# RWKV receptance projection in two halves of the contraction, one ahead of the output products

### What does this kernel compute?

```python
def rwkv7_time_mix(p, prev, wkv0, lw):        # p = h @ w_in, the RWKV columns
    shifted = jnp.concatenate([prev[:, None], pf[:, :-1]], axis=1)
    xm = pf + (shifted - pf) * lw['mu_shift']
    r, k, v, xw, xa, xg = split_cols(xm, [B_WIDTH] * 3 + [DECAY_LORA, AAA_LORA, GATE_LORA])
...
    def step(S, inp):
        r_t, w_t, k_t, v_t, kk_t, a_t = inp
        sa = jnp.einsum('bhij,bhj->bhi', S, -kk_t)
        S = (S * w_t[:, :, None, :] + sa[..., None] * (kk_t * a_t)[:, :, None, :]
             + v_t[..., None] * k_t[:, :, None, :])
        return S, jnp.einsum('bhij,bhj->bhi', S, r_t)
...
    S_last, ys = lax.scan(step, wkv0.astype(jnp.float32), xs)
...
    out = (yn + bonus.reshape(Bn, T, B_WIDTH)) * gate
```

### What was edited?

The projection is issued as two functions. `proj_r_begin` takes the waits of `proj_r` and the first four contraction steps, and is called ahead of `outputs_a`. `proj_r_end` takes the other four and the signal, and is called where `proj_r` was. The products, their bank and their accumulation are the same. Between the two halves other products write other banks.

```diff
--- before.py
+++ after.py
@@ -1297,7 +1297,12 @@
                     pass
                 proj(e, 12 + k, E0 if k == 2 else E1, "Pl", e)
 
-            def proj_r(e):
+            def proj_r_part(e, part):
+                for kc in range(part * 4, part * 4 + 4):
+                    ins = mm(pb[E0][:, :], Ws[:, kc, e % 4 * 128:e % 4 * 128 + 128], hc[e // 4 % 2][:, kc, :], kc == 0, kc == 7)
+                return ins
+
+            def proj_r_begin(e):
                 if not 0 <= e < NU:
                     return
                 chunk_ready(e)
@@ -1307,7 +1312,12 @@
                     pe.wait_ge(*DA.to("VtE", e - 5))
                 elif e >= 1:
                     pe.wait_ge(*DA.to("alT", e - 1))
-                proj(e, e % 4, E0, "Pr", e)
+                proj_r_part(e, 0)
+
+            def proj_r_end(e):
+                if not 0 <= e < NU:
+                    return
+                proj_r_part(e, 1).then_inc(*DP.by("Pr", e))
 
             def proj_k(e):
                 if not 0 <= e < NU:
@@ -1697,6 +1707,7 @@
                 norm_sum(t - 1)
                 step_L(t - 5, 4)
                 step_NW(t - 5, 4)
+                proj_r_begin(t)
                 outputs_a(t - 6)
                 norm_rows(t - 1)
                 rhs(t - 5, 0)
@@ -1705,7 +1716,7 @@
                 step_NW(t - 5, 5)
                 low_proj(t, 1)
                 low_proj(t, 0)
-                proj_r(t)
+                proj_r_end(t)
                 step_NW(t - 5, 6)
                 lower(t - 4)
```

### What does the profiler show before the change?

One profiled execution on the slowest core, in us unless ns is written; L12 is line 12 of the kernel. 1 busy time (PEld: TensorE's weight loads), 2 busy tenths in 40 slices (PEclk: granted clock), 3 DMA queues, 4 the chain that ended last, 5 costly groups with the idle time before them and its releaser, 6 DMA issues.

```text
span 2362.8 us, 64229 instructions; the slowest of 8 cores (2337.9 to 2362.8 us)
## 1 busy us (share of the span) xinstructions
PE 2060.6 (87%) x22996; PEld 1200.4 (51%) x23179; DVE 1274.1 (54%) x2111; ACT 980.9 (42%) x2243; POOL 620.6 (26%) x804
## 2 busy tenths in 40 slices
PE   2799999888478899898999997769999999999998
PEld 1455444443235666566656665535444455555443
DVE  3475665787456777677777875424334422222222
ACT  5466566555235665556556553301122321111111
POOL 0244222343222443444344442200101021111000
PEclk9999999999778998899999996659899999999999
DMA  9822513531210001341010006332333265454132
GB/s 234 184 106 105 118 47 63 134 103 47 73 35 24 27 10 33 38 66 32 23 30 16 18 10 124 80 67 55 107 113 76 83 110 58 54 55 53 63 108 89
DMA packets 152178, 169.69 MB, mean 72 GB/s; under 512 B 74524, under 2 KB 120220, under 8 KB 151232
## 3 DMA queue, kind: packets, MB, share of 16 engines
q1 hardware_dynamic: 66848, 122.27, 15.8%
q0 software_dynamic: 85024, 43.29, 15.0%
HBM read 157.95 MB, written 50.88 MB: 88 GB/s over the span
## 4 chain that ended last, share of the span: by engine, by line
PE 65%; DVE 14%; issue 9%; ACT 5%; POOL 3%; DMA 2%; DVEq 1%; SPq 0%; ACTq 0%; POOLq 0%
PE ps L1261 25%; PE ps L2681 13%; PE ps L2559 8%; PE ps L2724 7%; PE ps L477 4%; DVE t_nr L750 3%; PE ps L2544 2%; POOL t_kb L707 2%; ACT t_Pq L639 2%; DMA t_Axst<-x 1%; PE ps L2328 1%; DVE t_t2k L736 1%; DVE t_oq L787 1%; DVE t_t1k L735 1%; PE ps L1649 1%
## 5 line engine op out<-in xcount | busy, mean ns | idle before, releaser
L1261 PE MATMUL ps<-t_hc,t_Wr 128*128 128x512 bf16 (+1 forms) x804 | 197.9, 391 | 26.9 <-DMA t_bo<-bo 12.5
L477 PE MATMUL ps<-t_W,t_hT 128*128 128x512 bf16 x736 | 181.5, 395 | 12.5 <-issue 5.2
L2783 DVE TENSOR_TENSOR t_actT<-t_sgl,ps 128x410 bf16<-128x410 f32 (+1 forms) x110 | 64.1, 583 | 232.0 <-PE ps L2681 232.0
L2681 PE MATMUL ps<-t_hF,t_WG 128*128 128x410 bf16 (+1 forms) x880 | 170.9, 336 | 0.0
L2681 PE MATMUL ps<-t_hF,t_WU 128*128 128x410 bf16 (+1 forms) x880 | 170.9, 336 | 0.0
L639 ACT ACTIVATE t_Pq<-ps,t_nm 128x256 bf16<-128x256 f32 (+1 forms) x384 | 158.6, 442 | 22.1 <-DVE t_mx L758 14.6
L2724 PE MATMUL ps<-t_Wd,t_actT 128*128 128x512 bf16 (+1 forms) x733 | 160.7, 379 | 0.9 <-issue 0.2
L648 ACT COPY t_Pk<-ps 128x1024 bf16<-128x1024 bf16 (+1 forms) x96 | 82.5, 859 | 178.6 <-PE ps L526 178.6
L2733 ACT ACTIVATE t_sgl<-ps 128x410 f32<-128x410 f32 (+1 forms) x110 | 56.3, 512 | 238.3 <-PE ps L2681 238.3
L1261 PEld LDWEIGHTS ps<-t_hc,t_Wr 128*128 128x128 bf16 (+1 forms) x864 | 78.8, 100 | 112.1 <-issue 33.1
L1926 DVE TENSOR_TENSOR t_NW<-ps,t_NW 128x512 bf16<-128x512 f32 x128 | 88.4, 691 | 80.3 <-ACT t_NW L1862 65.6
(11 more groups left out here) (362 smaller groups left out, 4433.4 us busy)
## 6 DMA issues: line engine op xcount, KB each, us to landing
t_hc<-hT_scr SPq DMA_DIRECT2D x12, 1024.0 KB, 7.3
kv_p<-t_kv SPq DMA_DIRECT2D x21, 512.0 KB, 2.7
num_scr<-t_nr SPq DMA_DIRECT2D x32, 264.0 KB, 3.0
t_nr<-num_scr SPq DMA_DIRECT2D x16, 528.0 KB, 3.7
t_Axst<-x SPq DMA_DIRECT2D x16, 512.0 KB, 10.7
t_Rx<-x SPq DMA_DIRECT2D x16, 512.0 KB, 4.0
x_scr<-t_Rx SPq DMA_DIRECT2D x16, 512.0 KB, 2.8
t_Yx<-x_scr SPq DMA_DIRECT2D x16, 512.0 KB, 4.1
```

Of the source, the lines that this page charges most:

```text
L477: ins = pe.matmul(pb[M1_ if j == 1 else M0_], lhsT=hT[:, kc, tok0:tok0 + d * 127 + 1:d], rhs=W3[k % 2][j][:, kc, :], start=(kc == 0), stop ...
L1261: return pe.matmul(out, lhsT=lhsT, rhs=rhs, start=start, stop=stop, skip_group_check=True)
L2681: ins = pe.matmul(pb[2 * (k % 2) + j][:, 0:n_], lhsT=W[f % 2][:, kc, :], rhs=hF[:, kc, hc0:hc0 + n_], start=(kc == 0), stop=(kc == 7), ski ...
```

### How long did it take before?

| | before |
|---|---|
| median of three runs, us | 2362.8 |
| profiled execution, us | 2364.36 |
| its span on the slowest core, us | 2362.8 |
| spans of the eight cores, us | 2337.9 to 2362.8 |
| mean granted TensorE clock, by core | 0.925 to 0.939 |
| busy: PE / DVE / ACT / POOL | 87% / 54% / 42% / 26% |
| chain that ended last: PE / DVE / issue / ACT | 65% / 14% / 9% / 5% |

### What was expected?

TensorE was taken as the changed stage's busiest engine, 92 us of 100. With -6 to +13 us over 32 turns and up to 4 us for four turns, likeliest +4, it gave 2367 us, range 2352 to 2384.

### Faster or slower?

The edit hardly moved the run time (+0.45%).

| us | before | after |
|---|---|---|
| median of 15 runs | 2364.08 | 2374.09 |
| lowest run | 2355.6 | 2365.39 |
| profiled execution, span on the slowest core | 2362.8 | 2374.3 |
| spans of the eight cores | 2337.9 to 2362.8 | 2350.5 to 2374.3 |
| mean granted clock, by core | 0.925 to 0.939 | 0.931 to 0.941 |

The ratio after to before is 1.0045, 95% interval [1.0028, 1.0062]: slower by 10.6 us, a small loss that is clear of the noise. Runs that another state of the chip disturbed are left out of every ratio, which leaves two runs of the last experiment.

What follows compares the result with a forecast made beforehand.

Steps and rivals of the forecast that it cites:

- the likeliest loss: Whole kernel: likeliest +4 us, from all 32 turns and the four low-rank turns together.
- the -6 to +13 us given for all turns: Changed stage: between -0.2 and +0.4 us in each of 32 turns, -6 to +13 us.
- the 4 us given for them: Four low-rank turns: an earlier wait for VectorE's read of the shared bank, up to 4 us in all.
- the four products fill nothing where they are put: Between step 4 and the output products: no gap there, so four products, about 0.85 us, fill nothing.
- they delay what follows by 0.85 us: Behind the four moved products: row products end near 1202.3 instead of 1201.46, 0.85 us later.
- The 1.67 us between steps 5 and 6: Products between inverse steps 5 and 6: shrink from 1.67 to 0.85 us.
- the wait ahead of step 5 closes: Ahead of inverse step 5: the 0.31 us wait for VectorE's t_AR closes, worth 0.25 us in the turn shown.
- the slack behind step 5 is spent and step 6 starts where it did: Behind step 5: t_AR 0.7 us later spends 0.8 us of slack; step 6 starts near 1205.1, now 1205.06.
- in four turns the first half waits for VectorE to read the low-rank projection: Every fourth turn of the first half: first four products wait on the shared bank, up to 1 us each.

Runs made afterwards that it cites:

- the last experiment: Six projection products ahead of the outputs, two between inverse steps 5 and 6, in 28 turns, against the kernel before: 2382.08 and 2386.07 us, ratio 1.0083.

### Why the prediction of no change was right, and where its sum was too small

- The forecast was 2367 us, range 2352 to 2384, and no change within 2%. The kernel took 2374.09 us against 2364.08, ratio 1.0045 [1.0028, 1.0062]. The side and the range hold; the likeliest loss was put at 4 us, and it was about 10.6. The 28 turns cost 5.2 us, inside the -6 to +13 us given for all turns; the four cost 6.8 us, outside the 4 us given for them; and of the single steps several were wrong or too small.
- The main cause: the move took away work that TensorE had to do while it waited, and put work and a wait ahead of products that weren't waiting. TensorE takes its products in order. Between steps 5 and 6 of the triangular inverse, eight products had covered VectorE's sum and the reading of the low-rank projections; four don't, and the sum itself comes later. And in four turns the first half itself waits for a bank. About half of the loss is in each: with the split in those four turns alone the kernel took 1.0017 times the time of before (6.8 us in the traces), with the split in the other 28 alone 1.0020 (5.2 us), with both 11.4 us. The intervals of the two ratios, [1.0003, 1.0031] and [1.0005, 1.0035], are wide, so the halves are rough.
- That the four products fill nothing where they are put was right: between step 4 and the outputs there is no idle time for them to fill. That they delay what follows by 0.85 us was too small. The row products start 1.08 us later (2.03 us after step 4 instead of 0.95). With two, four and six products moved it was 0.66, 1.09 and 1.52 us (medians of turns at full clock): 0.215 us for each and 0.23 us more each time, for which no run shows a cause. The 1.67 us between steps 5 and 6 that the block was reckoned to take are seven of its eight products; the first has no record.
- That the wait ahead of step 5 closes was wrong, and rested on a misreading. The profile puts that gap (0.31 us in one unit) down to VectorE's `t_AR`, but in the kernel step 5 waits for copies and for the sum behind step 4, which VectorE does ahead of `t_AR`. With the first half moved behind the row products instead, `t_AR` ended 1.09 us ahead of step 5 and the gap stayed, 0.16 us. With the change it is 0.23 us; over all 32 turns such gaps came to 5.4 us before, 6.1 with the change and 6.6 in that run. So there was nothing to win there. What sets the gap stays open.
- That the slack behind step 5 is spent and step 6 starts where it did: the mechanism was right, the size was off. `t_AR` was taken to come 0.7 us later and came 1.09 us later (3.38 us after the start of step 4 in place of 2.29), and VectorE's sum follows it at a fixed 1.87 us. The 0.25 us between the end of the sum and the start of step 6 was left out as well. 1.09 + 0.25 less the slack of 0.79 is 0.55 us; step 6 starts 0.54 us later than before. It waits 0.33 us for the sum in that unit and 7.0 us in all over units 4 to 31, where it had waited for nothing. With `t_AR` on time and still only four products behind step 5, it waited 3.3 us in all: half of the wait is the short cover, half the late `t_AR`. With two products moved it was 0.0 us, with six 13.4 us (both without the four low-rank turns).
- That in four turns the first half waits for VectorE to read the low-rank projection, up to 1 us each: the wait was foreseen, its price was undersized. Three of the four waits are near 0.5 us, but that of unit 2 is 2.65 us on six of the eight cores and 1.61 on the other two. Where it is 2.65 us TensorE's granted clock is at 0.50 behind it, so the products behind it take twice as long: the row products took 1.98 us against 1.09 on core 1. The four turns cost 6.8 us, not up to 4.
- Not seen at all: the key projection waits for the first and second low-rank parts to be read from its bank, and the receptance products had stood in front of it as well. Six turns with some 0.45 us each, 2.8 us. With six products moved it is 5.1 us.
- The Trainium skill says in "TensorE: Matmul & The Clock Gate", section "Step-by-step: what each phase is for", that products stay in program order and only weight loads may be pulled ahead. This trace agrees: row products whose input was ready at 693.47 us started at 697.27, behind the four that waited.
- What stays open: with the first half behind the row products instead, the wait in the four turns was gone, the one ahead of step 6 was halved, and the kernel was as slow (1.0051 [1.0031, 1.0071]). Of its 10.5 us more idle time over units 4 to 31, 6.3 are those ahead of step 6 and of the key projection; the rest is spread over many small gaps and was not taken apart. Part of its time is clock and not waiting: units 0 to 4 took 1.8 us more at a granted clock of 0.75 instead of 0.78, and two cores ran units 4 to 16 at 0.93 and 0.92, some 8 and 13 us behind the others. Why the clock was lower there is open.

### What carries over to other kernels?

A block of products that waits for nothing is worth most where the engine would otherwise wait, so before moving half of it, subtract: the length of what stays has to cover the longest chain of copies and sums between the step ahead and the step behind, and every other reader that has been hiding under the same block. Follow that chain on every engine that it runs over: here the sum stood on VectorE behind three other operations, the first of which waited for products that the move had pushed back. A piece that is moved ahead takes its waits with it, and everything behind it on an in-order engine inherits them; look at the turns that differ (here every fourth of the first half, and the filling of the pipeline), not only at a steady one. If a piece must be moved, move what the slack holds and no more: two products of eight left the next step without a wait, four did not. And where a profile names the releaser of a wait, check in the kernel that the waiting step asks for it at all.

### What did the runs show of the hardware?

- A short wait can cost more than its length. Behind the wait of 2.65 us, projection products of 512 columns started about 0.43 us apart and not 0.215, and the window behind it has a granted clock of 0.50. The clock is at 0.50 from there for some 7 us on each of the six cores with that wait, and on all eight cores with the split in the four low-rank turns alone (waits of 2.65 to 3.04 us); before, it is at 1.00 there on all eight. It is no proof that the wait is the only cause: with the first half behind the row products the clock was at 0.50 at the same place on all eight cores, without this wait, from 8 us earlier on.
- Where there was more idle time the granted clock was higher, and gave part of the loss back. Over units 16 to 31 TensorE's idle time grew from 20.4 to 25.0 us, but the stretch only from 360.1 to 362.8: its mean granted clock went from 0.95 to 0.98 (means of the six cores with all records). From one step 6 to the next, 45 of 104 turns ran wholly at full clock before and 71 after; their means are 23.2 and 23.8 us, those of all 104 turns 24.0 and 24.2. With six products moved the clock was 0.97, and 33.1 us of idle time made the stretch 372.3 us all the same.
- The block of projection products cost more than its products where it stood between step 4 and the outputs: 0.23 us besides 0.215 us for each, with two, four or six of them. Behind the row products four of them took 0.83 us and nothing more (medians of turns at full clock).
